# Router fed with turned, un-normalized tokens; RMS factors moved into its weights and its logits

### What does this kernel compute?

```python
x = x + gt_m[:, None] * _rmsnorm_2(merged @ w_out[layer], g_mix_post[layer])
h2 = _rmsnorm_2(x, g_ffn_pre[layer]) * (1.0 + sc_f[:, None]) + sh_f[:, None]
# _rmsnorm_2(x, g) = x * rsqrt(mean(x*x) + 1e-6) * g
# _moe_ffn(h2, ...):
logits = (xf @ w_router + b_router).astype(jnp.float32)      # xf: h2 as (256, 1024), 32 experts
top_logit, top_e = lax.top_k(logits, TOP_K)                  # TOP_K = 4
top_w = jax.nn.softmax(top_logit, axis=-1)
...
xb = x_pad[idx]                                              # tokens of one block of one expert
a = _clamped_swiglu(xb @ w_gate[e] + b_gate[e], xb @ w_lin[e] + b_lin[e])
y = a @ w_down[e] + b_down[e]
```

### What does the change do?

The router's input is now the turned x itself. The feature factors are multiplied into a copy of the router's weights (`w_rg`), the shift goes through the router once for all tokens (a product of the shift, spread over 128 columns, with the weights, added to the bias), and the token's factor multiplies the logits. The two tiles are turned one after the other, ahead of both router products. The sum of squares, the root and the reciprocal are taken for each tile alone. `htok` of the first tile is made ahead of the first tile's logits on VectorE, that of the second tile behind the choice of experts, and in one pass by two factors and a second pass for the shift; the gather waits for both. The nine unread products at the head become four, with one more behind the router and one ahead of the gather.

```diff
--- before.py
+++ after.py
@@ -55,7 +55,7 @@
 PER = T // SLOTS
 ALPHA = 1.702
 LIMIT = 7.0
-WARM = 9
+WARM, WARM_CHOICE, WARM_PLACES = 4, 1, 1
 FFN_WARM, MIX_WARM = 4, 6
 ABSENT, CHOSEN = -3.0e38, 3.0e38
 NT2 = 2 * T
@@ -2490,7 +2490,7 @@
     ps, con = B.ps, B.con
-    names = (NORM + "tmp_ready x_ready htok_ready logits h2_copied max_ready exp_ready sel_ready counted chain wtok_ready wtok_turned wtok_copied listed ends_ready "
+    names = (NORM + "tmp_ready x_ready htok_ready logits h2_copied shift_mm shift_ready w_r_ready max_ready exp_ready sel_ready counted chain wtok_ready wtok_turned wtok_copied listed ends_ready "
              "gate_half lin_half down_half g_ready sig_ready a_ready scattered0 scattered1 added0 added1 st_turned "
              "st_copied s_ready gathered xg_ready xg_turned hg_ready a_turned at_ready y_ready t_read l_read y_gained x_done stored")
     with phase(nc, names) as (block, s):
@@ -2530,20 +2530,39 @@
         def _(pe):
-            for n in range(WARM):
-                nc.tensor.matmul(h_bank(1, 1), con("ident"), con("before")[:, 0, :], start=True, stop=True)
-            for t in range(TC):
-                pe.wait_ge(s["htok_ready"], t + 1)
+            def unread(bank, count):
+                for n in range(count):
+                    nc.tensor.matmul(bank, con("ident"), con("before")[:, 0, :], start=True, stop=True)
+            def turn(t):
+                pe.wait_ge(s["x_ready"], t + 1)
                 for k in range(KD):
-                    mm = nc.tensor.transpose(h_bank(t, k // 4)[:, (k % 4) * P:(k % 4 + 1) * P], B.htok[:, t, k * P:(k + 1) * P],
+                    mm = nc.tensor.transpose(h_bank(t, k // 4)[:, (k % 4) * P:(k % 4 + 1) * P], B.x[:, t, k * P:(k + 1) * P],
                                              con("ident"))
                     if k % 4 == 3:
                         mm.then_inc(s["x_turned"], 1)
+            def router(t):
                 for k in range(KD):
                     if k % 4 == 0:
                         pe.wait_ge(s["h2_copied"], 2 * t + k // 4 + 1)
-                    mm = nc.tensor.matmul(ps[:, t, 0:E], B.h2[:, k, t * P:(t + 1) * P], B.w_r[:, k, :], start=(k == 0), stop=(k == KD - 1))
+                    mm = nc.tensor.matmul(ps[:, t, 0:E], B.h2[:, k, t * P:(t + 1) * P], B.w_rg[:, k, :], start=(k == 0), stop=(k == KD - 1))
                 mm.then_inc(s["logits"], 1)
+            for k in range(KD):
+                mm = nc.tensor.matmul(h_bank(0, 0)[:, 0:E], B.mod[:, 24 + k:25 + k, 0].broadcast_to([P, P]), B.w_r[:, k, :],
+                                      start=(k == 0), stop=(k == KD - 1))
+            mm.then_inc(s["shift_mm"], 1)
+            unread(h_bank(1, 1), WARM)
+            pe.wait_ge(s["shift_ready"], 1)
+            turn(0)
+            turn(1)
+            pe.wait_ge(s["w_r_ready"], 1)
+            router(0)
+            router(1)
+            unread(ps[:, 3, :], WARM_CHOICE)
             pe.wait_ge(s["sel_ready"], TC)
             for t in range(TC):
@@ -2636,6 +2655,8 @@
                 pe.wait_ge(s["at_ready"], j + 1)
                 wide(landed, "d", lambda k: B.aT[:, k % 4, side(k // 4)], Y, "down_half", None)
+            unread(ps[:, 3, :], WARM_PLACES)
+            pe.wait_ge(s["htok_ready"], TC)
             pe.wait_ge(s["s_ready"], 1)
             gather()
             gathered_turn(0)
@@ -2656,16 +2677,24 @@
             act.wait_ge(s["tmp_ready"], 1)
             square_sums(nc, s, B, mixed[1], 1, 2)
             rstd_act(act, nc, s, B, slice(0, TC))
-            for t in range(TC):
+            def x_squares(t):
                 act.wait_ge(s["x_ready"], t + 1)
                 act.wait_ge(s["squared"], TC + t)
                 square_sums(nc, s, B, B.x[:, t, :], TC + t, t)
-            rstd_act(act, nc, s, B, slice(TC, 2 * TC), 2)
-            for t in range(TC):
+            def turned_tokens(t):
                 for half in range(2):
                     act.wait_ge(s["x_turned"], 2 * t + half + 1)
                     nc.scalar.copy(B.h2[:, 4 * half:4 * half + 4, t * P:(t + 1) * P],
                                    h_bank(t, half).rearrange("p (k c) -> p k c", c=P)).then_inc(s["h2_copied"], 1)
+            x_squares(0)
+            turned_tokens(0)
+            rstd_act(act, nc, s, B, slice(TC, TC + 1), 2)
+            turned_tokens(1)
+            x_squares(1)
+            rstd_act(act, nc, s, B, slice(TC + 1, TC + 2), 3)
             for t in range(TC):
                 act.wait_ge(s["max_ready"], t + 1)
                 nc.scalar.activation(B.wtok[:, t, :], B.lg[:, t, :], ACT.Exp, bias=B.rmax[:, t:t + 1]).then_inc(s["exp_ready"], 1)
@@ -2704,7 +2733,7 @@
                 act.wait_ge(s[f"added{t}"], total + 1)
                 act.wait_ge(s["squared"], 2 * TC + t)
                 square_sums(nc, s, B, B.acc[:, t, :], t, 0)
-            rstd_act(act, nc, s, B, slice(0, TC), 3)
+            rstd_act(act, nc, s, B, slice(0, TC), 4)
         @block.vector
         def _(dve):
@@ -2725,39 +2754,42 @@
                 if n:
                     dve.wait_ge(s["squared"], 1)
                 tt(B.acc[:, t, :], mixed[t], B.rows[:, 0, :], ALU.mult).then_inc(s["tmp_ready"], 1)
+            dve.wait_ge(s["shift_mm"], 1)
+            ch.link(tt(B.v2("b_router"), B.v2("b_router"), h_bank(0, 0)[:, 0:E], ALU.add))
+            tt(B.w_rg, B.w_r, bcast(B.gains[:, 2, :], 2, E), ALU.mult).then_inc(s["w_r_ready"], 1)
+            nc.vector.memset(B.lgx[:, :, E:], ABSENT).then_inc(s["shift_ready"], 1)
             dve.wait_ge(s["tmp_ready"], TC)
             rstd_dve(dve, nc, s, B, slice(0, TC), TC)
             dve.wait_ge(s["rstd_ready"], 1)
             for t in range(TC):
                 stt(B.x[:, t, :], B.acc[:, t, :], B.stats[:, 3, t:t + 1], B.x[:, t, :], ALU.mult, ALU.add).then_inc(s["x_ready"], 1)
-            def gained(t):
-                dve.wait_ge(s["x_ready"], t + 1)
-                tt(B.htok[:, t, :], B.x[:, t, :], B.rows[:, 1, :], ALU.mult).then_inc(s["x_scaled"], 1)
             def normalized(t):
-                dve.wait_ge(s["x_scaled"], t + 1)
-                stt(B.htok[:, t, :], B.htok[:, t, :], B.stats[:, 3, TC + t:TC + t + 1], B.rows[:, 2, :], ALU.mult, ALU.add).then_inc(
-                    s["htok_ready"], 1)
-            gained(0)
-            rstd_dve(dve, nc, s, B, slice(TC, 2 * TC), 2 * TC, 2)
+                ch.link(stt(B.htok[:, t, :], B.x[:, t, :], B.stats[:, 3, TC + t:TC + t + 1], B.rows[:, 1, :], ALU.mult, ALU.mult))
+                tt(B.htok[:, t, :], B.htok[:, t, :], B.rows[:, 2, :], ALU.add).then_inc(s["htok_ready"], 1)
+            dve.wait_ge(s["x_ready"], TC)
+            rstd_dve(dve, nc, s, B, slice(TC, TC + 1), TC + 1, 2)
             dve.wait_ge(s["rstd_ready"], 2)
             normalized(0)
-            gained(1)
-            normalized(1)
-            ch.did(nc.vector.memset(B.lgx[:, :, E:], ABSENT))
+            dve.wait_ge(s["shift_ready"], 1)
             for t in range(TC):
+                if t == 1:
+                    rstd_dve(dve, nc, s, B, slice(TC + 1, TC + 2), 2 * TC, 3)
+                    dve.wait_ge(s["rstd_ready"], 3)
                 dve.wait_ge(s["logits"], t + 1)
-                ch.link(tt(B.lg[:, t, :], ps[:, t, 0:E], B.v2("b_router"), ALU.add))
+                ch.link(stt(B.lg[:, t, :], ps[:, t, 0:E], B.stats[:, 3, TC + t:TC + t + 1], B.v2("b_router"), ALU.mult, ALU.add))
                 ch.link(nc.vector.max(B.top[:, t, :], B.lg[:, t, :]))
                 ts(B.rmax[:, t:t + 1], B.top[:, t, 0:1], -1.0, None, ALU.mult).then_inc(s["max_ready"], 1)
                 ch.link(nc.vector.memset(B.top[:, t, TOPK:], ABSENT))
                 ch.link(nc.vector.match_replace(B.chosen[:, t, :], B.top[:, t, :], B.lgx[:, t, :], CHOSEN))
                 tt(B.sel[:, t, :], B.chosen[:, t, 0:E], B.lg[:, t, :], ALU.is_gt).then_inc(s["sel_ready"], 1)
+            normalized(1)
             dve.wait_ge(s["sel_ready"], TC)
             dve.wait_ge(s["counted"], 1)
@@ -2848,8 +2880,8 @@
             for t in range(TC):
                 dve.wait_ge(s[f"added{t}"], total + 1)
                 tt(B.htok[:, t, :], B.acc[:, t, :], B.rows[:, 3, :], ALU.mult).then_inc(s["y_gained"], 1)
-            rstd_dve(dve, nc, s, B, slice(0, TC), 3 * TC, 3)
-            dve.wait_ge(s["rstd_ready"], 3)
+            rstd_dve(dve, nc, s, B, slice(0, TC), 3 * TC, 4)
+            dve.wait_ge(s["rstd_ready"], 4)
             dve.wait_ge(s["y_gained"], TC)
             for t in range(TC):
                 stt(B.x[:, t, :], B.htok[:, t, :], B.stats[:, 3, t:t + 1], B.x[:, t, :], ALU.mult, ALU.add).then_inc(s["x_done"], 1)
@@ -2899,6 +2931,7 @@
             spent = B.con_all[:, B.con_kept:]
             (B.y, B.xg) = [spent[:, at:at + D // 2] for at in (0, 512)]
             B.S, B.ST = [spent[:, at:at + T].rearrange("p (t c) -> p t c", c=P) for at in (1024, 1280)]
+            B.w_rg = spent[:, 1280:1280 + T].rearrange("p (k e) -> p k e", e=E)
```

### What does the profiler show before the change?

One profiled execution on the slowest core, in us unless ns is written; L12 is line 12 of the kernel. 1 busy time (PEld: TensorE's weight loads), 2 busy tenths in 40 slices (PEclk: granted clock), 3 DMA queues, 4 the chain that ended last, 5 costly groups with the idle time before them and its releaser, 6 DMA issues. The chain is left out here.

```text
span 2587.0 us, 33116 instructions
## 1 busy us (share of the span) xinstructions
PE 2481.3 (96%) x12914; PEld 1655.1 (64%) x12915; DVE 1219.4 (47%) x2003; ACT 867.1 (34%) x1431; POOL 28.2 (1%) x57
## 2 busy tenths in 40 slices
PE   9999999999999999999899998999999999999997
PEld 6789998888888999788777886333333333333332
DVE  6557747765765864765544556322221212212123
ACT  6445545544445554544534444001000110001001
POOL 0000000000000000000000000000000000000000
PEclk9999999999999999999999999999999999999999
DMA  9664445764764443675431236999999999999975
GB/s 356 236 212 144 134 134 189 263 247 176 259 217 141 158 145 124 239 265 196 134 103 52 88 106 243 380 428 428 429 428 428 429 429 428 429 429 428 429 333 211
DMA packets 113469, 687.32 MB, mean 266 GB/s; under 512 B 20673, under 2 KB 22097, under 8 KB 87793
## 3 DMA queue, kind: packets, MB, share of 16 engines
q1 hardware_dynamic: 105840, 656.47, 65.4%
q0 software_dynamic: 7520, 29.37, 3.2%
q10 hardware_dynamic: 2, 0.01, 0.0%
HBM read 683.70 MB, written 2.11 MB: 265 GB/s over the span
## 5 line engine op out<-in xcount | busy, mean ns | idle before, releaser
L2583 PE MATMUL ps<-wexp_all_second,con_all_whole 128*64 128x512 f32 x3168 | 706.8, 596 | 28.7 <-DMA wexp_all_second<-in_w_lin 28.5
L2583 PEld LDWEIGHTS ps<-wexp_all_second,con_all_whole 128*64 128x64 f32 x3168 | 220.9, 137 | 470.2 <-issue 397.0
L299 PE MATMUL ps<-h_hi_first,w_hi_first 128*128 128x256 f32 x848 | 247.5, 292 | 1.0 <-DVE h_lo_first L254 1.0
L299 PE MATMUL ps<-hi_gu_first,h_hi_first 128*128 128x512 f32 x616 | 244.9, 398 | 1.3 <-DVE lo_gu_first L409 1.3
L301 PE MATMUL ps<-h_hi_first,w_lo_first 128*128 128x256 f32 x848 | 240.4, 283 | 0.0
L300 PE MATMUL ps<-h_lo_first,w_hi_first 128*128 128x256 f32 x848 | 240.3, 283 | 0.0
L301 PE MATMUL ps<-hi_gu_first,h_lo_first 128*128 128x512 f32 x616 | 240.1, 390 | 0.0
L300 PE MATMUL ps<-lo_gu_first,h_hi_first 128*128 128x512 f32 x616 | 240.0, 390 | 0.0
L409 DVE TENSOR_TENSOR lo_gu_first<-raw_gu_first,hi_gu_first 128x1024 fp32r<-128x1024 f32 x182 | 212.8, 1222 | 31.6 <-ACT hi_gu_first L404 31.6
L977 DVE TENSOR_TENSOR w_lo_first<-raw_first,w_hi_first 128x1024 fp32r<-128x1024 f32 x122 | 149.0, 1223 | 129.4 <-ACT w_hi_first L970 128.3
L404 ACT CAST hi_gu_first<-raw_gu_first 128x1024 fp32r<-128x1024 f32 x182 | 179.4, 1052 | 10.4 <-DMA raw_gu_first<-in_ffn_wgu 10.4
(11 more groups left out here) (484 smaller groups left out, 3922.8 us busy)
## 6 DMA issues: line engine op xcount, KB each, us to landing
wexp_all_second<-in_w_gate SPq DMA_DIRECT2D x64, 2048.0 KB, 23.0
wexp_all_second<-in_w_lin SPq DMA_DIRECT2D x64, 2048.0 KB, 25.6
wexp_all_second<-in_w_down SPq DMA_DIRECT2D x64, 2048.0 KB, 20.4
raw_gu_first<-in_ffn_wgu SPq DMA_DIRECT2D x154, 512.0 KB, 5.0
raw_first<-in_w_mix SPq DMA_DIRECT2D x138, 512.0 KB, 3.4
raw_d_first<-in_ffn_wd SPq DMA_DIRECT2D x60, 512.0 KB, 5.7
raw_second<-in_w_mix SPq DMA_DIRECT2D x57, 512.0 KB, 3.3
wada_first<-in_w_ada POOLq DMA_DIRECT2D x48, 512.0 KB, 5.8
```

Of the source, the lines that this page charges most:

```text
L299: nc.tensor.matmul(out, w_hi, x_hi, start=start, stop=False, skip_group_check=True)
L2583: mm = nc.tensor.matmul(dst[side(half), :], lhs(k), B.wexp[2 * "gld".index(kind) + part][:, k % 4, half * HALF:(half + 1) * HALF], start=( ...
```

### How long did it take before?

| what | value |
|---|---|
| time, median of 3 runs | 2590.7 us (2586.09 to 2591.06) |
| the profiled execution: its time, its span | 2588.79 us, 2587.0 us |
| first instruction of the mixture stage in the timeline | 1588.41 us |
| chain that ended last, by engine | DMA 23%, PE 14%, DVE 1% |
| its two largest parts | DMA wexp_all_second<-in_w_lin 23%, PE ps L2583 11% |
| expert products, L2583 | 3168 of them, 706.8 us busy, mean 596 ns |
| DMA from 1660 us on to 2500 us | 428 to 429 GB/s |
| chain from 1828.76 us to 2504 us | a wait of 25.6 us for in_w_lin and 3.68 us of L2583, in turn |

### What did the forecast say?

The prediction took the kernel as bound by the expert-weight stream (428 to 429 GB/s) from about 1660 us on. The head's 2.5 us, with the second normalization hidden, summed to -2.5 us (0.1%); forecast 2587.8 us, range 2584.5 to 2591.5.

### Did it help?

Run time stayed within half a per cent, down by 0.2%.

Over 20 executions each, the changed kernel took 2583.74 us (median; 2578.97 to 2587.51) and the kernel before 2588.39 us (2585.08 to 2591.55). The ratio is 0.998, 95% interval 0.9975 to 0.9986, so the change gives 3.6 to 6.5 us.

What follows compares the result with a forecast made beforehand.

Steps and rivals of the forecast that it cites:

- a lead of the head: Around the first block: gaps in the expert-weight stream make an earlier first block worth its full lead, up to some 7 us.
- The head's term: From x to the second choice in the mixture stage's head: end at 1602.6 instead of 1605.1 us, 2.5 us less.
- The extra work ahead of x: On VectorE at the head: bias, scaled weights and a memset come before x and cost about 0.7 us.
- The second normalization: On VectorE behind the choice: its 2.5 us just fit beside the count, during which VectorE had idled 2.50 us.
- the clock's term of the sum: TensorE through the first block's lin products: no gain counted; half clock from fewer unread products possible, +6.9 us, about 2595.
- The likeliest case, "within 0.2%": Whole kernel: time within 0.2% of the kernel before, chance 0.63; faster by over 0.2% had 0.32, slower 0.05.

### Why the prediction had the path right and the time wrong

Times in this part count from the issue of the mixture stage's first weight load, where nothing else is said. The second choice is the choice of experts for the second tile of tokens; the down load is the first load of the second expert's down weights, which waits for the first block's down products. Half clock means that TensorE's granted clock was 0.50, which is 1.2 GHz of its 2.4 GHz.

The main cause of the outcome: the second choice comes earlier, at 14.30 us instead of 16.50, and the stage's end follows with it. The lead of 2.20 us grew to 3.83 us at the down load (52.65 instead of 56.48 us), because in this pair of traces the first block also lost less to half clock. The stage's end follows that load one to one: the stage became 3.88 us shorter, and the median of 20 executions fell by 4.65 us, from 2588.39 to 2583.74 (3.6 to 6.5 by the interval of the ratio).

**What bounds the kernel was read rightly.** The prediction said that a lead of the head is worth its full size up to about 7 us, because the stream of expert weights has gaps around the first block and none behind it. In eight traces, of the kernel before, the changed one and variants of both, the stage was 941.76 to 942.13 us longer than the time of the down load, while that time itself ran from 49.63 to 56.48 us. The second expert's first gate load, which is issued about 24 us sooner, is not the one that counts: with two unread products added to the kernel before, it went out 4.58 us earlier, the down load 3.00, and the stage was 3.04 us shorter. Behind the first block the stream ran at 428 to 429 GB/s. The Trainium skill, page "DMA: Bandwidth & Descriptors", section "Where 436 GB/s comes from", names 435 GB/s as the ceiling of the fabric, and the trace comes within 2% of it.

**The head's term, 2.5 us, measured 2.20 in the changed kernel's trace, by a sum whose parts were off both ways.** The prediction put the end of the second choice at 1602.6 us of the span before, which is 14.2 us after the load; it was 14.49. The extra work ahead of x (bias, scaled weights, memset) cost 0.45 us, not 0.7. The prediction gave no time to the four unread products that are left at the head. They follow the narrow products that multiply the shift by the router's weights. The clock fell as these ended, at 2.0 us, and the unread products took 5.38 us; the first turn waited for them until 7.04 us after the first weight load, 1.9 us after its x was there. In a trace of the same instructions up to the router (the unread product behind it left out) the clock stayed at full there, they took 3.68 us, and the second choice started at 12.77 us: a lead of 3.7 us, not 2.2. So the head's gain was 2.2 us in one trace and 3.7 in the other, as the clock went. The prediction's 2.5 lies between them, and that it came so near to the first is partly luck.

**The second normalization hides beside the count, as said.** The prediction gave its 2.5 us no cost. In the changed kernel it ends at 16.95 us and the work on the places starts at 16.99; the 2.50 us for which VectorE had waited for the count are gone, and the lead is 2.20 us on both sides of it.

**The step that failed is the clock's term of the sum, which was taken as zero.** The prediction subtracted the lead at the choice and let the clock come in only as a danger: fewer unread products might keep it at half and cost 6.9 us. In the pair of traces it came the other way. In the kernel before, half clock reached from 16.1 to 29.9 us, over the gather, the turn of the gathered tokens and the beginning of the first gate products; in the changed kernel from 12.2 to 22.6. The turn and the gate products ran at full clock instead of half and added 0.56 and 1.24 us to the lead. That is 2.20 - 0.18 (a little lost between choice and gather) + 0.56 + 1.24 = 3.82 us at the first lin product, and it was still 3.83 us at the down load. The clock's part is therefore about 1.6 us in these two traces. That the change brings it about is not shown (below).

**The added unread products are not the reason.** The changed kernel without the two late ones took 2583.88 us, ratio 0.9981 (0.9973 to 0.999) to the kernel before, and its clock was back at 23.1 us, where the changed kernel's was at 22.6. Nor is the half-clock stretch fixed by the order: a second trace of the kernel before, unchanged, had the clock back at 23.7 instead of 29.9 us, and its stage was 997.80 instead of 998.59 us. The Trainium skill, page "TensorE: Matmul & The Clock Gate", section "What's actually happening", names two clock states, 1.2 and 2.4 GHz, and says that how many products of one kernel run at the lower one before the clock rises is "run-variable". The two traces agree, here in the middle of a kernel: the same instructions, and the return to full clock 6 us apart.

**What is shown and what stays open.** Five traces of the changed order have the second choice at 12.77 to 14.30 us and stages of 991.4 to 994.7 us (mean 993.6); two of the kernel before have the choice at 16.50 and 16.51 us and stages of 997.8 and 998.6 (mean 998.2). That difference of 4.6 us is near the medians' 4.65. Of it 2.2 to 3.7 us are the earlier choice. With the trace of the kernel before with two added unread products (choice at 16.50, stage 995.55 us) the old order's mean is 997.3, and the difference 3.8. The rest is where the half-clock stretches fall in the first block. From the second choice to the down load the three traces of the old order took 37.0 to 40.0 us and the five of the new 36.0 to 39.5. These ranges overlap, so whether the new order makes the stretches fall better on average isn't settled. A part of the medians' difference can also lie ahead of the stage, where the change touches nothing: the stage began at 1588.41 to 1592.85 us of the span in the three traces of the old order and at 1585.55 to 1589.13 us in the five of the new, and nothing here tells scatter from an effect. Which number of unread products at the head is best is open too: with one instead of four the trace was the shortest (991.43 us), but the median was 2585.33 us.

**The time itself was missed by more through its starting point than through the gain.** The prediction started from 2590.7 us, the median of three executions; over 20 it is 2588.39. Of the 4.06 us between 2587.8 forecast and 2583.74 measured, 2.31 are this base; without them the time would have lain inside the range. The other 1.75 are the gain: 4.65 us measured against the 2.9 that lie between 2590.7 and 2587.8. The sum gave only 2.5 of these 2.9, and no term stands for the other 0.4. The likeliest case, "within 0.2%", came true only just: the ratio is 0.998, and its interval, 0.9975 to 0.9986, reaches over that bound.

### What carries over to other kernels?

When a stage is bound by a stream of loads whose buffers the first block frees, find the load whose issue the end follows, by subtracting its time from the end in several traces; a lead counts only as it arrives at that load. A chain of small steps can be shortened by moving a normalization off it (factors into the weights, the token's factor onto the logits) if the full-size passes fit into an existing wait. For gains of a few microseconds compare times within the stage as well as whole times, take more than one trace of each kernel, and take the base from more than three executions.

### What did the runs show of the hardware?

Two executions of one kernel have TensorE at half clock at different places: 16.1 to 29.9 and 50.2 to 53.7 us of the stage in one, 16.7 to 23.7 and 47.5 to 54.4 us in the other, with the same instructions. The same 32 down products took 7.96 us with half clock at their beginning and 7.09 us in a variant whose clock did not fall there. Four unread products of the same form took 3.68 us in one trace and 5.38 us in another, behind the same narrow products, as the clock stayed at full in one and fell to half in the other. And code ahead of the stage that no variant touches let it start at anything from 1585.55 to 1592.85 us, a spread of 7.3 us, larger than the gain that was measured.
